# Stages between the output projection and the expert loop rearranged, and the last scatter and store by parts

## The edit

- Each moe stage starts with its gate rows, and the gate is copied between the two sums of squares. In layer 0 the eight units of (1, 1) run as 3, 1, 2 and 2 between transposes, router and logits. In layer 1 the first four units of (1, 2) run ahead of the transposes of the layer's first norm; ring slots change with that.
- The modulation of the second norm is shared by ScalarE and VectorE, four blocks of hT each.
- A small activation on an unused tile is issued ahead of the sums of squares (Sqrt) and ahead of the modulation (Sigmoid).
- The shared expert's second up projection runs in two parts behind the selection's matmuls, with the matmuls of the block list between them. On VectorE the second chunk's split, the list and the shared product change places; `place_tokens`, `count_blocks` and `rank_blocks` hold lines that stood in `route` and `block_list`.
- The last scatter of a loop runs all yh parts and then the yl parts, and the residual of chunk 0 waits for its own parts alone. The final norm's product and the stores go by halves of a chunk.

```diff
-        odd_units = (list(zip(sect(1, "low", "high"), (6, 7, 9, 10))) + [(("grp", 1, 0), 8)]
-                     + list(zip([("out", 1, i) for i in range(4)], (11, 0, 1, 3)))
-                     + list(zip(ada(1, 2), (4, 2, 5, 6, 7, 9, 10, 8)))
+        odd_units = (list(zip(sect(1, "low", "high"), (6, 7, 9, 10)))
+                     + list(zip(ada(1, 2, range(4)), (11, 0, 1, 3))) + [(("grp", 1, 0), 8)]
+                     + list(zip([("out", 1, i) for i in range(4)], (4, 2, 5, 14)))
+                     + list(zip(ada(1, 2, range(4, KD)), (6, 7, 9, 10)))
...
+            def load_table(func):
+                nc.scalar.activation(unused[:], eps[:, 0:1], func)
-            def square_sums(n):
+            def square_sums(n, between=lambda: None):
+                load_table(ACT.Sqrt)
...
+                    if c == 0:
+                        between()
...
             def moe(l):
-                square_sums(2 * l + 1)
-                modulate(2 * l + 1)
-                copy_gate(l, 1)
+                square_sums(2 * l + 1, lambda: copy_gate(l, 1))
+                load_table(ACT.Sigmoid)
+                modulate(2 * l + 1, range(4))
                 act.wait_ge(halves_filled, l + 1)
                 nc.scalar.copy(lsum[:], PS[:, 7, 0:T]).then_inc(halves_taken, 1)
                 act.wait_ge(logits_filled, l + 1)
                 nc.scalar.activation(sc[:], PS[:, 7, HB:HB + TC * E].rearrange("p (c e) -> p c e", c=TC), ACT.Sigmoid
                                      ).then_inc(scores_ready, 1)
...
-                        V.scalar_tensor_tensor(out=x[:, c, :], in0=x[:, c, :], scalar=stat[:, c:c + 1],
-                                               in1=gates[:, 0, :], op0=ALU.mult, op1=ALU.mult).then_inc(out_ready, 1)
+                        for h in range(2):
+                            cols = slice(h * 512, (h + 1) * 512)
+                            V.scalar_tensor_tensor(out=x[:, c, cols], in0=x[:, c, cols], scalar=stat[:, c:c + 1],
+                                                   in1=gates[:, 0, cols], op0=ALU.mult, op1=ALU.mult
+                                                   ).then_inc(out_ready, 1)
...
-            def split_x(l):
+            def split_x(l, cs):
...
-            def residual(l, which):
+            def residual(l, which, ready=None):
                 dve.wait_ge(gate_ready, 2 * l + which + 1)
                 for c in range(TC):
                     if which == 0:
                         dve.wait_ge(out_filled, 4 * l + 2 * c + 2)
+                    else:
+                        ready(c)
...
             def route(l):
-                split_x(l)
+                split_x(l, range(1))
...
                 V.tensor_tensor(sel[:], bz[:], bz2[:], ALU.not_equal).then_inc(sel_ready, 1)
+                if l == 0:
+                    take_row(1, 1)
                 dve.wait_ge(sel_ready, l + 1)
...
             def moe(l):
                 f = main[l]
                 scale_x(2 * l + 1, range(1))
-                take_row(1, 1 + l)
+                if l == 1:
+                    take_row(1, 2)
                 scale_x(2 * l + 1, range(1, TC))
                 if l == 1:
                     params(1, 1)
+                modulate(2 * l + 1, range(4, KD))
                 route(l)
+                place_tokens(l)
+                count_blocks(l)
+                split_x(l, range(1, TC))
+                rank_blocks(l)
                 for n in range(2):
                     slot_weight_columns(n, n)
                     one_hot(n, n).then_inc(f.hot_ready, 1)
-                dve.wait_ge(shared_silu, l + 1)
-                V.tensor_tensor(shid.rearrange("p m t -> p (m t)"), PS[:, 5, :], shs, ALU.mult
-                                ).then_inc(shared_hidden, 1)
                 for n in range(2, 4):
                     one_hot(n, n).then_inc(f.hot_ready, 1)
                 block_list(l)
+                dve.wait_ge(shared_silu, l + 1)
+                V.tensor_tensor(shid.rearrange("p m t -> p (m t)"), PS[:, 4, :], shs, ALU.mult
+                                ).then_inc(shared_hidden, 1)
...
-                dve.wait_ge(f.scattered, trips + PAIRS)
-                residual(l, 1)
+                residual(l, 1, lambda c: dve.wait_ge(half_scattered, l + 1) if c == 0
+                         else dve.wait_ge(f.scattered, trips + PAIRS))
...
             def moe(l):
                 n = 2 * l + 1
+                pe.wait_ge(gate_ready, 2 * l + 1)
+                gate_rows(l, 1)
                 if l == 0:
                     pe.wait_ge(params_ready, 3)
-                    ada_units(1, 1)
-                    transposes(n)
+                    ada_units(1, 1, range(3))
+                    transposes(n, range(1))
+                    ada_units(1, 1, range(3, 4))
+                    transposes(n, range(1, TC))
+                    ada_units(1, 1, range(4, 6))
                 else:
-                    ada_units(1, 2)
+                    ada_units(1, 2, range(4, KD))
                     transposes(n, range(1))
                     param_columns(1, 1)
                     transposes(n, range(1, TC))
-                pe.wait_ge(gate_ready, 2 * l + 1)
-                gate_rows(l, 1)
                 pe.wait_ge(hT_ready, KD * (n + 1))
...
                 ins.then_inc(halves_filled, 1)
+                if l == 0:
+                    ada_units(1, 1, range(6, KD))
...
-                pe.wait_ge(row_taken, 5 + l)
-                for j in range(2):
-                    if j:
-                        pe.wait_ge(gate_ready, 2 * l + 2)
+                def shared_up(j, m):
                     s = landed_wait(("shared", l, j))
                     wv = slot_view(s, KD)
-                    for m in range(2):
-                        for k in range(KD):
-                            ins = M(PS[:, 4 + j, m * HB:(m + 1) * HB], wv[:, k, m::2], hT[:, k, :],
-                                    start=(k == 0), stop=(k == KD - 1))
-                    if j == 0:
-                        ins.then_inc(shared_used, 1)
-                ins.then_inc(shared_filled, 1)
+                    for k in range(KD):
+                        ins = M(PS[:, 5 - j, m * HB:(m + 1) * HB], wv[:, k, m::2], hT[:, k, :],
+                                start=(k == 0), stop=(k == KD - 1))
+                    return ins
+                pe.wait_ge(gate_ready, 2 * l + 2)
+                shared_up(0, 0)
+                shared_up(0, 1).then_inc(shared_used, 1)
                 pe.wait_ge(sel_ready, l + 1)
                 pe.wait_ge(scores_ready, l + 1)
                 for c in range(TC):
...
                     ins = M(PS[0:E, 6, HB + P:HB + P + 1], sel[:, c, :], ones[:, 0:1],
                             start=(c == 0), stop=(c == TC - 1))
                 ins.then_inc(pos_filled, 1)
+                pe.wait_ge(row_taken, 5 + l)
+                shared_up(1, 0)
+                pe.wait_ge(count_ready, l + 1)
+                blocks = need[0:E, NMORE + 1:NMORE + 2]
+                M(PS[0:E, 2, 0:1], before[0:E, 0:E], blocks, start=True, stop=False)
+                M(PS[0:E, 2, 0:1], ident[0:E, 0:E], blocks, start=False, stop=True).then_inc(cum_filled, 1)
+                shared_up(1, 1).then_inc(shared_filled, 1)
+                pe.wait_ge(over_ready, l + 1)
+                for t, col in enumerate((ones[0:E, 0:1], blocks)):
+                    ins = M(PS[0:1, 3, 8 + t * LIST:8 + (t + 1) * LIST], col, over[0:E, :], start=True, stop=True)
+                ins.then_inc(list_filled, 1)
                 f = main[l]
                 B = f.base
                 pe.wait_ge(f.hot_ready, 2)
-                pe.wait_ge(split_ready, l + 1)
+                pe.wait_ge(split_ready, TC * (l + 1))
                 gather(f, 0, 0)
...
+                    if b == 3:
+                        pe.wait_ge(ctl_ready, l + 1)
...
-                scatter(f, trips + PAIRS)
+                pe.wait_ge(f.y_high, trips + PAIRS)
+                for part in (yh, yl):
+                    if part is yl:
+                        pe.wait_ge(f.y_split, trips + PAIRS)
+                    for c in range(TC):
+                        for h in range(2):
+                            ins = M(PS[:, 2 * c + h, :], hotT[:, c, 0:P], part[:, h * 512:(h + 1) * 512],
+                                    start=False, stop=False, skip_group_check=True)
+                        if part is yl and c == 0:
+                            ins.then_inc(half_scattered, 1)
+                ins.then_inc(f.scattered, 1)
...
+            ada_units(1, 2, range(4))
             transposes(2)
...
-            for c in range(TC):
-                act.wait_ge(out_ready, c + 1)
-                act.dma_start(out_d[c * P:(c + 1) * P, :], x[:, c, :]).then_inc(stored, 16)
+            for n in range(2 * TC):
+                c, h = n // 2, n % 2
+                act.wait_ge(out_ready, n + 1)
```

(33 more changed lines are left out.)

## What the kernel has to compute

```python
for l in range(2):
    mod = silu(c) @ ada_w[l] + ada_b[l]
    sh1, sc1, g1, sh2, sc2, g2 = split(mod, 6)
    h = rmsnorm(x, norm1_g[l]) * (1 + sc1) + sh1
    x = x + g1 * mixer(h)                          # ends in an output projection
    h = rmsnorm(x, norm2_g[l]) * (1 + sc2) + sh2
    scores = sigmoid(h @ w_router)                 # 64 experts in 8 groups
    idx = top 8 experts of the 4 best groups of scores + bias
    wts = 2.5 * scores[idx] / sum(scores[idx])
    routed = sum over idx of wts * ((silu(h @ w1[e]) * (h @ w3[e])) @ w2[e])
    shared = (silu(h @ s1) * (h @ s3)) @ s2
    x = x + g2 * (routed + shared)
return rmsnorm(x, final_g)
```

## Baseline

| quantity | before |
|---|---|
| median of 3 runs (lowest to highest) | 1358.74 us (1358.03 to 1360.0) |
| the profiled execution: its own time / span | 1359.47 / 1357.6 us |
| TensorE busy, share of the span | 1296.3 us, 95% |
| VectorE / ScalarE busy | 378.8 / 351.0 us |
| chain that ended last: TensorE / VectorE / ScalarE / DMA | 89% / 6% / 2% / 2% |
| DMA: bytes moved, mean rate | 506.20 MB, 373 GB/s |
| DMA rate 340 to 700 us (first expert loop) | 422 GB/s |
| DMA rate 760 to 800 us (layer 1, before the experts) | 196 GB/s |

### Its profile

How to read it: one execution, slowest core, us unless ns; L and a number is a source line. 1 busy time by engine, 2 the same in 40 slices (tenths; PEclk the granted TensorE clock), 3 DMA queues, 4 the chain that set the end, 5 groups by cost and what they waited for, 6 DMA issues and landing times.

```text
span 1357.6 us, 17401 instructions
## 1 busy us (share of the span) xinstructions
PE 1296.3 (95%) x6548; PEld 678.1 (50%) x6548; DVE 378.8 (28%) x1151; ACT 351.0 (26%) x623; POOL 7.3 (1%) x31
## 2 busy tenths in 40 slices
PE   4999999999999999999997998999999999999996
PEld 1865446454454455445444746445544544554443
DVE  1395243222122222212123325122221222222123
ACT  2035131222222222222222203222222222222222
POOL 1000000000000000000000000000000000000000
PEclk9999989999999999999998999999999999999999
DMA  9997755999999999999998465899999999999991
GB/s 368 396 419 295 301 207 207 420 421 421 422 421 422 422 421 421 422 422 422 420 415 316 163 240 232 330 421 420 421 422 421 422 422 421 422 421 422 421 420 65
DMA packets 79799, 506.20 MB, mean 373 GB/s; under 512 B 8072, under 2 KB 9224, under 8 KB 23440
## 3 DMA queue, kind: packets, MB, share of 16 engines
q1 hardware_dynamic: 78880, 504.13, 90.2%
q10 hardware_dynamic: 880, 1.52, 0.3%
HBM read 504.57 MB, written 1.05 MB: 372 GB/s over the span
## 4 chain that ended last, share of the span: by engine, by line
PE 89%; DVE 6%; ACT 2%; DMA 2%; issue 0%; SPq 0%; DVEq 0%; ACTq 0%
PE PS L1229 32%; PE PS L1260 17%; PE PS L1212 10%; PE PS L1271 9%; PE PS L1199 4%; PE PS L1178 4%; DVE gates L1022 3%; PE PS L1357 2%; DMA ring<-in_ada_w 2%; PE PS L1142 2%; PE PS L1387 1%; PE PS L1238 1%; PE PS L1304 1%; PE PS L1245 1%; ACT hT L534 1%; PE PS L1284 1%
## 5 line engine op out<-in xcount | busy, mean ns | idle before, releaser
L1260 PE MATMUL PS<-ring,hidT 128*64 128x512 f32 x1024 | 233.8, 598 | 1.4 <-DVE hidT L928 1.4
L1229 PE MATMUL PS<-ring,xn 128*64 128x512 f32 x1024 | 225.3, 592 | 0.0
L1229 PE MATMUL PS<-ring,xg 128*64 128x512 f32 x1024 | 225.2, 592 | 0.0
L942 DVE SCALAR_TENSOR_TENSOR yl<-PS,wslot,yh 128x1024 fp32r<-128x1024 f32 x66 | 84.7, 1284 | 264.5 <-ACT yh L638 264.5
L1229 PEld LDWEIGHTS PS<-ring,xg 128*64 128x64 f32 x1024 | 73.6, 137 | 146.2 <-issue 146.2
L1229 PEld LDWEIGHTS PS<-ring,xn 128*64 128x64 f32 x1024 | 73.4, 137 | 145.3 <-issue 145.0
L1212 PE MATMUL PS<-hot,xh 128*128 128x256 f32 x512 | 139.3, 305 | 6.0 <-DVE hot L885 4.7
L1260 PEld LDWEIGHTS PS<-ring,hidT 128*64 128x64 f32 x1024 | 67.8, 136 | 119.7 <-issue 109.6
L1212 PE MATMUL PS<-hot,xl 128*128 128x256 f32 x512 | 126.7, 281 | 0.0
L1212 PEld LDWEIGHTS PS<-hot,xh 128*128 128x128 f32 x512 | 96.8, 189 | 56.8 <-issue 49.2
L628 ACT ACTIVATE hid<-PS 128x256 f32<-128x256 f32 (+1 forms) x66 | 25.3, 384 | 385.6 <-PE PS L1229 374.6
(11 more groups left out here) (209 smaller groups left out, 950.2 us busy)
## 6 DMA issues: line engine op xcount, KB each, us to landing
ring<-in_moe_w SPq DMA_DIRECT2D x402, 1024.0 KB, 13.4
ring<-in_ada_w SPq DMA_DIRECT2D x48, 1024.0 KB, 13.8
ring<-in_ev_w_in SPq DMA_DIRECT2D x10, 1024.0 KB, 15.7
ring<-in_sh_w SPq DMA_DIRECT2D x6, 1024.0 KB, 11.0
ring<-in_ev_w_out SPq DMA_DIRECT2D x4, 1024.0 KB, 11.9
ring<-in_od_w_in SPq DMA_DIRECT2D x4, 1024.0 KB, 15.5
ring<-in_od_w_out SPq DMA_DIRECT2D x4, 1024.0 KB, 14.3
x<-in_x SPq DMA_DIRECT2D x1, 1024.0 KB, 5.3
```

Of the source, the lines that this page charges most:

```text
L942: V.scalar_tensor_tensor(out=yl[:].rearrange("p (b n) -> p b n", b=2), in0=PS[:, 4:6, :], scalar=wslot[:, 0:1], in1=yh[:].bitcast(F32).rea ...
L1229: ins = M(PS[rows, 6, :], xg[gp][:, k, tokens], w13[:, :, k, :], start=(k == 0), stop=(k == KD - 1))
L1260: ins = M(PS[rows, 4 + h, :], hidT[:, j, rows], slot_view(slots[2][0], 2)[:, j, h * 512:(h + 1) * 512], start=(j == 0), stop=(j == 1))
```

## A guess before measuring

The prediction took TensorE to set the pace, in the expert loops and the stretches before them. Savings of about 4, 3.5, 3 and 3.5 us summed to 14 us, perhaps one more from the clock, giving 1344.5 us, range 1340 to 1351 us.

## On the chip

The changed kernel takes 1336.63 us (median of 4 runs, 1334.64 to 1340.55) against 1359.08 us for the kernel before on the same chip.

The account below looks back on a forecast made before the run.

Parts of the forecast that it names:

- TensorE sets the pace, and time saved ahead of a loop comes off the end: Expert loops: TensorE never waits for a load there, so time taken off its path ahead of a loop shortens the kernel.
- Layer 1 ahead of the logits, four units into the first norm's wait and a shared modulation, about 4 us: Layer 1, before logits: four units moved save 3.5 us, shared modulation about 1.9, gate rows cost 1.1; about 4 us.
- Layer 0 ahead of the logits, about 3.5 us: Layer 0, before logits: its eight units stay but fill the waits for xn, hT and lsum, saving about 3.5 us.
- The shared expert's second half behind the selection, 1.5 us a layer: Both layers, after logits: the 2.4 us one-hots wait and about 0.8 us around the list go; net 1.5 us each.
- The new wait for the shared product: Shared expert, each layer: VectorE has more work ahead of the shared product, so a new wait of 1 to 1.7 us.
- Last scatter by parts, table load and stores by halves, 3.5 us: Loop ends: scatter about 1.2 us and table load 0.3 us at each of two, stores perhaps 0.5; together 3.5 us.
- A better clock in the shared expert of layer 0 could add one: Layer 0's shared expert: a better clock could save one more us, on top of the 14 us sum.
- The way to end slower, waits for weights at the loops' start or a falling clock: Loops: rearranged loads make TensorE wait or its clock fall, losing 20 us, time 1365 us; slower was given 0.02.

## Afterwards

### Why the forecast of 1344.5 us was too slow

The main cause of the measured 22.5 us has two parts. About 14 us are work and waits taken off TensorE's path, as forecast. The other 8 to 9 us are TensorE's clock, of which the forecast had one at most: the waits that the change filled had let it fall to half speed for the matmuls behind them. Filling the waits of the kernel before with useless matmuls, with nothing moved, brought 1359.2 down to 1352.2 us.

- **TensorE sets the pace, and time saved ahead of a loop comes off the end: right.** Both loops take 485.3 us before and after.
- **Layer 1 ahead of the logits, four units into the first norm's wait and a shared modulation, about 4 us: right.** The stretch from the output's end to the logits lost 5.38 us, of which 1.61 are the router at the higher clock (3.58 to 1.97 us); 3.8 are left.
- **Layer 0 ahead of the logits, about 3.5 us: nearly right.** It lost 5.16 us; 1.77 are the router's clock (3.70 to 1.93) and 0.52 the logits' (1.12 to 0.60), so 2.9 are left.
- **The shared expert's second half behind the selection, 1.5 us a layer: right in the sum.** Layer 1 lost 1.75 us. Layer 0 lost 4.92, of which 1.59 are the shared expert's clock (15.47 us in the kernel before, 13.88 at full speed), 1.37 the first shared down projection's (3.09 and 1.72) and 0.29 that of the gather behind it (1.24 and 0.95), so 1.67 are left. The new wait for the shared product came, with 0.7 and 0.6 us instead of 1 to 1.7.
- **Last scatter by parts, table load and stores by halves, 3.5 us: right.** The kernel's end, from the last down projection on, lost 2.06 us and the layer boundary 2.49, of which useless matmuls in the boundary's waits alone gave 0.88: 3.7 us. The residual's start moved by 1.36 us (8.52 to 7.16 us after the start of the last down projection). It now waits for ScalarE's copy of a last gather, which ended at 714.50 us, where the release before it had been the scatter.
- **"A better clock in the shared expert of layer 0 could add one": the term that was mis-sized.** By rows, the clock gave 1.77 + 0.52 + 1.59 + 1.37 + 0.29 in layer 0, 1.68 in layer 1's input projection and 1.61 in its router: 8.8 us, besides the boundary's transposes. The forecast counted each wait at its own length and left the router, the logits and the input projection out of the sum as unchanged; it did not read the granted clock behind the waits. Path terms alone add up to 2.9 + 3.8 + 3.4 + 3.7 = 13.8 us, against 14 forecast.
- **The way to end slower, waits for weights at the loops' start or a falling clock: did not come.** No up projection waited for a load, and the clock moved the other way.

Undoing one part at a time bears this out. With the modulation on one engine again the kernel took 1342.6 us, and in layer 1 a wait of 3.2 us was followed by a router at 3.71 us. With the four units back behind the output it took 1346.8 us, and layer 1's input projection 30.95 us for 27.91. With the shared expert's order as before it took 1343.2 us. By the traces, longer waits and moved work account for 2.8 of the 5.9 us that the first cost (1.4 in each layer), for 3.4 of the 10.2 us of the second and for 3.4 of the 6.5 us of the third; most of the rest is the clock behind the waits. Of the second's 10.2 us, 3 lie ahead of layer 0's output, which it does not touch; in its trace the clock fell to 0.50 there, and why it did so in that run stays open. Layer 0's new order, the last scatter, the early table loads and the stores by halves were not undone alone: for these there are the rows and no run.

How much the clock gives differs from run to run. The four runs of the changed kernel took 1334.64, 1336.57, 1336.69 and 1340.55 us at mean granted clocks of 0.996, 0.992, 0.992 and 0.989; the kernel before had 0.980 to 0.986 in ten runs. The profile shown is the run of 1334.64 us, which is why its span is 24.7 us shorter than the one of before. 1.25 us of that lie ahead of layer 0's output, where TensorE's work was left alone and the clock of 140 to 145 us was 0.75 before and 1.00 after.

That a wait sends TensorE back to the lower clock is also what the Trainium skill says, in "TensorE: Matmul & The Clock Gate", section "HAM oscillation — how this bites in real kernels", of a kernel that waits for loads; the trace agrees, with a clock of 0.50 behind waits for VectorE and ScalarE. The same page of the Trainium skill, section "What's actually happening", says of a kernel's start that the point at which the clock rises varies between runs. Here, in the middle of a kernel, its fall varied: in one execution of the kernel before, the same wait of 2.4 us for the one-hots was followed by a clock of 0.59 in layer 0 and of 1.00 in layer 1.

### What to carry to other kernels

A wait of the engine that sets the pace costs its length and can cost the slower clock of the work behind it, so read the granted clock of the windows behind each wait before pricing its removal. Small units of independent work are best put where that engine would stand idle; here even useless matmuls in the waits paid, 7 us. A matmul group that takes nearly twice its time elsewhere (router 3.6 and 1.95 us) is such a place.

### What the runs showed of the hardware that was not expected

Behind a wait of 2.2 us the granted clock stood at 0.50 for about 9 us, with TensorE busy again for most of it: in layer 0 of the kernel before from 195 to 204 us, with work again from 195.6 us on. The same wait does not always have the same outcome. The wait of 2.4 us for the one-hots lowered the clock in layer 0 of the kernel before (0.59) but not in its layer 1 (1.00 throughout); with the shared expert's order put back it lowered it in both (0.55). Ahead of layer 0's output, in work of TensorE that no edit touches, it waits 2.8 us for ScalarE in all six traces: from 140 to 145 us the clock behind it was 0.75 in the kernel before, 0.66 with useless matmuls in the later waits, 0.50 with the four units put back behind the output, and 1.00 in the other three. In the six traces the start up to layer 0's output took from 153.79 to 157.84 us. The loops ran at 421 to 422 GB/s in every kernel and took 485.25 to 485.29 us.
